# Weight conversions through the weight ring: whole tiles in place of two half-tile staging buffers, and an eighth slot

**Profiler page.** The page is one execution under the profiler, slowest core; times in us unless marked ns, Lnnn a source line. Parts: engine busy times, 40 slices in busy tenths (PEclk is TensorE's granted clock), DMA queues, the critical chain, the costliest instruction groups (busy, mean ns, idle before and its releaser), DMA issues.

```text
span 5204.6 us, 85805 instructions; the slowest of 8 cores (5157.1 to 5204.6 us)
## 1 busy us (share of the span) xinstructions
PE 4827.4 (93%) x29137; PEld 2776.5 (53%) x29137; DVE 2107.6 (40%) x3165; ACT 1629.3 (31%) x2569; POOL 1149.6 (22%) x1083
## 2 busy tenths in 40 slices
PE   5988999999869899899999999999997789999998
PEld 3554555555435555555545655566644335555553
DVE  2226454545454423333222354434455453543422
ACT  2223332423444221222112243423334532332312
POOL 1313131312121212212111231312111231231210
PEclk9999999999989999999999999999998899999999
DMA  9974788877657867767467666766555544534534
GB/s 203 204 175 144 187 219 209 218 191 220 206 159 194 221 187 210 200 193 212 131 193 190 182 189 192 201 184 180 162 185 193 171 141 146 172 127 154 165 103 153
DMA packets 358024, 945.16 MB, mean 182 GB/s; under 512 B 38880, under 2 KB 117088, under 8 KB 350432
## 3 DMA queue, kind: packets, MB, share of 16 engines
q1 hardware_dynamic: 302880, 819.85, 49.4%
q0 software_dynamic: 54720, 119.82, 14.9%
HBM read 858.21 MB, written 201.12 MB: 204 GB/s over the span
## 4 chain that ended last, share of the span: by engine, by line
PE 69%; DMA 14%; DVE 7%; issue 4%; ACT 3%; POOL 1%; SPq 1%; DVEq 0%; ACTq 0%; POOLq 0%
PE ps L964 38%; PE ps L1014 18%; PE ps L1057 5%; DMA wgu_s<-arena 5%; PE ps L1612 4%; DMA arena<-wgu_h 2%; DMA wdn_s<-arena 2%; PE ps L1079 2%; DMA arena<-wgu_s 2%; DVE arena L1332 1%; DVE arena L1328 1%; SPq L117 1%; DVE arena L1336 1%; DVE arena L1201 1%; DMA arena<-fS 1%
## 5 line engine op out<-in xcount | busy, mean ns | idle before, releaser
L964 PE MATMUL ps<-arena 128*128 128x384 bf16 (+2 forms) x15136 | 2627.2, 335 | 107.1 <-DMA arena<-wgu_s 37.0
L964 PEld LDWEIGHTS ps<-arena 128*128 128x128 bf16 x15136 | 1483.7, 99 | 1203.1 <-issue 159.3
L1014 PE MATMUL ps<-arena 128*128 128x384 bf16 (+2 forms) x7568 | 1353.7, 341 | 28.4 <-ACT arena L1298 11.7
L975 DVE TENSOR_TENSOR arena<-arena,ps 128x384 bf16<-128x384 bf16 (+2 forms) x946 | 532.3, 569 | 1804.6 <-PE ps L964 1373.6
L1014 PEld LDWEIGHTS ps<-arena 128*128 128x128 bf16 x7568 | 755.0, 100 | 603.7 <-issue 64.0
L973 ACT ACTIVATE arena<-ps 128x384 bf16<-128x384 f32 (+2 forms) x946 | 468.5, 501 | 1507.4 <-PE ps L964 1405.1
L874 POOL TENSOR_TENSOR arena<-arena 128x768 f32<-128x768 f32 (+2 forms) x287 | 504.6, 1758 | 1194.0 <-ACT arena L872 1162.1
L872 ACT ACTIVATE arena<-arena 128x768 f32<-128x768 f32 (+1 forms) x287 | 228.3, 795 | 903.7 <-DVE arena L1021 517.6
L1021 DVE SCALAR_TENSOR_TENSOR arena<-ps,arena 128x384 f32<-128x384 f32 (+2 forms) x344 | 215.9, 630 | 608.7 <-PE ps L1014 519.2
L924 POOL TENSOR_SCALAR arena<-arena 128x768 bf16<-128x768 f32 (+2 forms) x252 | 267.4, 1061 | 575.7 <-DVE arena L917 549.0
L917 DVE TENSOR_TENSOR arena<-arena 128x768 f32<-128x768 f32 (+2 forms) x296 | 296.1, 1007 | 91.7 <-POOL arena L924 66.8
(11 more groups left out here) (116 smaller groups left out, 2476.8 us busy)
## 6 DMA issues: line engine op xcount, KB each, us to landing
arena<-wgu_s SPq DMA_DIRECT2D x506, 512.0 KB, 4.7
arena<-wdn_s SPq DMA_DIRECT2D x368, 352.0 KB, 3.6
arena<-wmod_h POOLq DMA_DIRECT2D x72, 512.0 KB, 9.4
hB<-arena SPq DMA_DIRECT2D x24, 1536.0 KB, 9.6
arena<-hB SPq DMA_DIRECT2D x24, 1536.0 KB, 10.4
arena<-win_s SPq DMA_DIRECT2D x66, 512.0 KB, 4.5
arena<-wgu_h POOLq DMA_DIRECT2D x132, 256.0 KB, 6.2
wgu_s<-arena SPq DMA_DIRECT2D x132, 256.0 KB, 5.3
```

The lines of the kernel that those rows point to most:

```text
L964: ins = e.matmul(ps[:, 0:n], ap[:, kc * 256 + u * 128:kc * 256 + u * 128 + 128], NT[nx][:, kc, off:off + n], start=(kc == 0), stop=(kc == ...
L975: P.op("dve", lambda e: e.tensor_tensor(hid[:, j, off:off + n], sg[q][:, 0:n], PS[banks[1]][:, 0:n], ALU.mult), reads=[R_sg[q], R_ps[banks ...
L1014: ins = e.matmul(ps[:, 0:n], ap[:, jj * 128:jj * 128 + 128], hid[:, j, off:off + n], start=(j == 0), stop=(j == JC - 1))
```

**Starting point.**

| what | value |
|---|---|
| time, median of 3 runs | 5196.2 us (lowest 5188.27) |
| profiled execution: its own time / span of the slowest core | 5206.26 us / 5204.6 us |
| busy: PE / DVE / ACT / POOL | 4827.4 / 2107.6 / 1629.3 / 1149.6 us |
| granted TensorE clock, mean of each core | 0.963 to 0.974 |
| float32 gate-up half tile, GpSimd's queue | 132 issues, 256 KB, 6.2 us to landing |
| bf16 store of it, SyncE's queue | 132 issues, 256 KB, 5.3 us to landing |
| load of a converted gate-up tile, SyncE's queue | 506 issues, 512 KB, 4.7 us to landing |
| packets under 2 KB / all DMA packets | 117088 / 358024 |

**Computes.**

```python
def ffn_sublayer(h, mod, k0, g, w_gu, w_down):
    shift, scale, gate = mod[..., k0, :], mod[..., k0 + 1, :], mod[..., k0 + 2, :]
    n = rmsnorm(h, g) * (1 + scale) + shift
    gt, up = jnp.split(n @ w_gu, 2, axis=-1)
    return h + 0.5 * gate * ((jax.nn.silu(gt) * up) @ w_down)
...
    for l in range(DEPTH):                      # DEPTH = 2
        mod = adaln(c, w_mod[l], b_mod[l])
        h = ffn_sublayer(h, mod, 0, ...)        # and the same for the 256 context tokens
        ...                                     # w_in, three token mixers, w_out
        h = mix_out(h, mod, y_lru, ga, u, v, f, gmlp_ws[l], gmlp_bs[l], w_out[l])
        h = ffn_sublayer(h, mod, 6, ...)
    return rmsnorm(h, final_norm_g)
```

**Patch.** A conversion becomes a tile of the ring: its float32 load goes into a ring slot in its turn (GpSimd's queue), and when its turn comes it is stored to scratch from that slot (SyncE's queue) and released; the slot's next load then waits for that store. One conversion is now a whole tile instead of a half, and the pump runs half as often (every 4th unit instead of 2nd, every 6th instead of 3rd), for the modulation tiles too, which were whole before. The two staging tiles are gone, and the ring has eight slots. The stores use the semaphore of their slot.

```diff
-RING = 7
+RING = 8
...
-    stg = [A.alloc([1024], BF16)[0] for _ in range(2)]
...
+            elif k == "cv":
+                f, n = (wout_h[key[2], key[3]], 1536) if key[1] == "wo" else scratch_of(key[1:])[1:]
+                P.dma("pool", ap[:, 0:n], f, writes=[res], key=res.name)
...
-        def cv_flush():
-            if cv["pend"] is not None:
-                q, dst, n, res, grp = cv["pend"]
-                P.dma("sp", dst, stg[q][:, 0:n], reads=[R_stg[q]], writes=[res], key=f"cvs{q}", group=grp)
-                cv["pend"] = None
-
-        def convert(src, dst, n, res, grp):
-
-            cv_flush()
-            q = cv["n"] % 2
-            cv["n"] += 1
-            P.dma("pool", stg[q][:, 0:n], src, writes=[R_stg[q]], key=f"cvl{q}")
-            cv["pend"] = (q, dst, n, res, grp)
...
+        def convert(key):
+
+            tt, ap, res = acquire(("cv",) + key)
+            if key[0] == "wo":
+                dst, n = wout_s[key[1]][key[2]][:, 0:1536], 1536
+            else:
+                dst, _, n = scratch_of(key)
+            P.dma("sp", dst, ap[:, 0:n], reads=[res], writes=[scr(key)], key="so" + res.name)
+            ring.release(tt)
...
         def precast(key):
-            s, f, n = scratch_of(key)
-            return halves(f, s, n, key)
+            return [lambda: convert(key)]
...
-                    slow_bg += mod_steps(0, 5, 6) + precast_wo(0) + mod_steps(0, 6, 9) + precast_ffn(1) + [cv_flush]
+                    slow_bg += mod_steps(0, 5, 6) + precast_wo(0) + mod_steps(0, 6, 9) + precast_ffn(1)
...
-                every = 2 if l == 0 else 3
+                every = 4 if l == 0 else 6
...
-                run(with_pump(units, 2), bg)
+                run(with_pump(units, 4), bg)
...
-                run(with_pump(du, 2), bgd)
+                run(with_pump(du, 4), bgd)
```

More of the change, by code:

```diff
@@ L548, in program @@
         R_HL = Res("HL")
-        R_stg = [Res("stg0"), Res("stg1")]
         R_l0 = [Res("thr0"), Res("thi0"), Res("S0")]
@@ L660, in acquire @@
             return t, ap, res
-        cv = {"n": 0, "pend": None}
-        def cv_flush():
-            if cv["pend"] is not None:
-                q, dst, n, res, grp = cv["pend"]
-                P.dma("sp", dst, stg[q][:, 0:n], reads=[R_stg[q]], writes=[res], key=f"cvs{q}", group=grp)
-                cv["pend"] = None
-        def convert(src, dst, n, res, grp):
-            cv_flush()
-            q = cv["n"] % 2
-            cv["n"] += 1
-            P.dma("pool", stg[q][:, 0:n], src, writes=[R_stg[q]], key=f"cvl{q}")
-            cv["pend"] = (q, dst, n, res, grp)
-        def halves(src, dst, n, key):
-            m = n // 2
-            return [lambda a=a: convert(src[:, a:a + m], dst[:, a:a + m], m, scr(key), key) for a in (0, m)]
+        def convert(key):
[6 more added lines that the diff above has]
+            ring.release(tt)
         def precast(key):
-            s, f, n = scratch_of(key)
-            return halves(f, s, n, key)
+            return [lambda: convert(key)]
         def precast_wo(l):
-            return [x for t in range(4) for x in halves(wout_h[l, t], wout_s[l][t][:, 0:1536], 1536, ("wo", l, t))]
+            return [x for t in range(4) for x in precast(("wo", l, t))]
         def precast_ffn(idx):
@@ L1716, in program @@
                 if l == 0 and i == 2:
-                    slow_bg += mod_steps(0, 5, 6) + precast_wo(0) + mod_steps(0, 6, 9) + precast_ffn(1) + [cv_flush]
+                    slow_bg += mod_steps(0, 5, 6) + precast_wo(0) + mod_steps(0, 6, 9) + precast_ffn(1)
                 if l == 1 and i == 0:
-                    slow_bg += precast_wo(1) + precast_ffn(3) + [cv_flush]
-                every = 2 if l == 0 else 3
+                    slow_bg += precast_wo(1) + precast_ffn(3)
+                every = 4 if l == 0 else 6
                 units = with_pump(units, every)
@@ L1885, in program @@
                         slow_bg += precast(("wi", 1, t))
-                    slow_bg += precast_ffn(2) + [cv_flush]
-                run(with_pump(units, 2), bg)
+                    slow_bg += precast_ffn(2)
+                run(with_pump(units, 4), bg)
                 bgd = []
```

**After the run.** New time over old: 0.9908, so faster.

The changed kernel takes 5147.82 us (median of four runs; 5140.4 us the lowest) against 5192.24 us for the kernel before in the same comparison: ratio 0.9908, 95% interval 0.9885 to 0.993, so it is 0.9% faster. The profiled execution took 5140.4 us, its slowest core 5138.9 us.

The account below looks back on a forecast made before the run. The prediction took TensorE to bound the kernel, busy 4827.4 of 5204.6 us, so only idle time could move. Its sum was 5196 - 36 + 15 = 5175 us, range 5115 to 5230.

Parts of the forecast that it names:

- thinner prefetch: Gate-up: conversions hold about a third of the slots, so eight carry some five useful tiles instead of seven; part of 15 us.
- The queues pay heavily for the staging tiles: GpSimd's queue waits 579.1 + 416.5 us for stores, SyncE's 455.1 + 340.7 plus 343.3 for float32 loads; most goes.
- A third of 107.5 us: TensorE's waits for weights, normalization and gating total 107.5 us at most; a third taken as gained, about 36 us.
- The list: TensorE's waits: weights 37.0, 5.1 and 9.8 us (gate-up, down, output projection); GpSimd's normalization and gating 27.2 and 28.4.
- I count 15 us: Loss forecast for fewer useful tiles and store holds during gate-up, plus leftover conversions before layer 1: 15 us together.
- the burst at the layer's end: About eight conversions left undone by layer 0 go at once ahead of layer 1's first gate-up tiles; part of 15 us.
- Each store makes the loads late, 5460 us: Rival: late float32 loads make TensorE wait about 2 us at some 130 conversions; 5460 us; slower by over 2%: 0.06.

**Why the prediction was right, and where its reasons were wrong.**

The time (5148 us against a forecast of 5175, range 5115 to 5230) and the direction were right. The sum was not: a gain of 36 us less a loss of 15 us was forecast; by stage (mean of cores 4 to 7, in the profiled executions) the gain is 97 us in layer 0 up to the fourth block of its second FFN, and 44 us of it are given back by the end of layer 1's first block. Both terms were put at little more than a third of their size, and one error hid part of the other: that the total came within 27 us is in part luck.

**The main cause of the gain: conversion stores hold SyncE's queue for less time.** The program waits for the highest value issued on a semaphore, and all conversion stores of before shared two, so a weight load behind a store waited until that store had landed, whichever tile it was for. In the third and fourth blocks of layer 0's second FFN the queue waited 318.4 of 441 us for the stores of 61 half tiles, and TensorE was idle for 42.0 us (core 5). With the store semaphores alone raised from two to sixteen, and staging tiles, half tiles and seven slots kept, these waits fell to 37.5 us, the two blocks from 228.8 and 211.7 us to 208.1 and 193.3, and the kernel took 5156.9 us, against 5182.7 to 5195.5 us in four runs of the kernel before on the same chip (5236.9 us in a fifth, with a clock of 0.96 on one die).

The changed kernel shortens the same waits in another way. Its stores use their slots' own semaphores, but the slot's reload stands next in the queue and waits for the store even so (in block four 12 waits after 13 stores); only there is one store for a whole tile instead of two for its halves. Its conversions also come later, because the modulation tiles ahead of them are pumped half as often: its third block has no conversion at all, and is short for that reason. So what the cheaper conversions are worth is not seen in blocks three and four but in blocks four to six, against the kernel before with nothing changed but its modulation tiles at half rate, which runs about as many conversions there (76 half tiles stored, 35 whole tiles in the changed kernel, core 5):

| kernel | SyncE's waits for stores in blocks four and five, core 5 | length of blocks four to six, mean of cores 4 to 7 |
|---|---|---|
| before, modulation tiles at half rate | 327.3 of 433.0 us | 569.7 us |
| the changed kernel with seven slots | 207.5 of 397.8 us | 517.6 us |
| the changed kernel | 170.1 of 385.6 us | 505.4 us |
| before, half rate and sixteen store semaphores | 30.5 of 387.2 us | 502.7 us |

The change to the conversions is worth 52 us there without the eighth slot; where the store waits nearly vanish and nothing else changes, it is 67 us. That it is the whole tile which does it in the changed kernel, and not the slots' own semaphores or the float32 load issued a ring ahead, is argued from the count of waits; no kernel changed one of these alone.

**The second cause: modulation tiles at half rate.** Pumped every second unit before, they took a ring slot beside each gate-up tile. At half rate, and nothing else changed, the second block fell from 217.5 to 203.8 us, as in the changed kernel, the first from 425.7 to 412.3, and the third from 228.8 to 200.3. Alone this gives no time (5191.6 us), since the conversions come later and cost as much there; with the sixteen semaphores as well the kernel took 5118.6 to 5120.7 us. Whether the tiles cost their slots or their DMA traffic was not tried apart.

**The eighth slot: half of the net gain or more.** The forecast counted it only as part of a thinner prefetch. The seven stages from layer 0's second FFN to layer 1's first block, as the parts of the change come in one by one: 1555.6 us before, 1558.1 with modulation tiles at half rate, 1545.4 with the conversions in the ring as well, 1515.9 with the eighth slot as well (the changed kernel). The first FFN's second block is 10 us longer with seven slots (278.7 against 268.9 us, on the two cores without a lowered clock there). Over the whole time, cores 4 to 7 took 5164.3 us in the mean with seven slots, against 5188.5 us for the kernel before on that chip, so 24 us of gain are left; with eight slots it was 52 us on these cores (5173.7 to 5121.4 us).

**"The queues pay heavily for the staging tiles": the wrong cause.** With sixteen semaphores and half-rate modulation tiles the staging tiles stayed, GpSimd still waited 951 us for their stores, and the kernel was 20 to 33 us faster than the changed one. GpSimd's long waits for stores were idle time that cost nothing that shows. And of the 343.3 us in which SyncE's queue waited for float32 loads, 141.4 us lie in the first 540 us, where the first weights arrive without staging; the change left them at 140.2 us.

**"A third of 107.5 us": the term that was mis-sized.** 97 us were won, by all causes together. The list took three groups of TensorE's idle time with the releaser nearest to it. A late queue also came out under other names: in blocks three and four before (core 5), 25.1 us of TensorE's idle time ended with a GpSimd cast, ahead of a group of matmuls that the list left out:

```profile
PE ps L1294 <- POOL arena L1288: 25.1, 3, 15.8
```

15.5 us of it were left with sixteen semaphores, and 1.2 in the changed kernel. And the list was a total of the span, where the stretch of layer 0's second FFN had to be read: idle time in its blocks two to four (length less busy time) went from 54.4 to 2.8 us, mean of cores 4 to 7.

**"I count 15 us" for thinner prefetch and the burst at the layer's end: mis-sized too, 44 us.** Both were there: 10 us in blocks five and six, and 34 us in layer 1's first block (172.0 to 205.6). With the eight left-over conversions spread into that block in place of the burst it took 178.1 us and the kernel 5107.6 to 5111.2 us, so the burst is 27.5 us of it. In the burst, store and reload alternate on SyncE's queue, emitted with no matmul unit between them.

**"Each store makes the loads late, 5460 us": not seen.** The price of a store was forecast well (about 5 us; measured 170.1 us for 28 stores in blocks four and five, 6 us each), but TensorE did not wait 2 us at each: in those two blocks, with 28 conversions, it was idle for 3.8 us (core 5).

That the wait stands in SyncE's queue and not in the DMA is as the Trainium skill has it (DMA: Bandwidth & Descriptors, section "Anatomy of one DMA — SWDGE (gpsimd) path"): DMA engines do not wait on semaphores, the issuing sequencer does. The trace agrees so far as it shows this: in blocks three and four before, SyncE's queue itself stood 318.4 of 441 us at its waits for stores. The same page (section "Why a DMA increments its semaphore by 16 and not by 1") asks for one semaphore for each slot in flight, not one for a stream: where two transfers in flight share one, early completions of the second can fill the count that stands for the first. No run here shows that. It gives this as a rule of correctness; here the form of the wait that this program uses on shared semaphores, for the highest value issued, cost 39 us in two blocks until the stores were spread over sixteen.

**What to carry to other kernels.**

Where a wait goes to the newest value of a shared DMA semaphore, every consumer of an old transfer waits for the newest one: look for an in-order queue whose issues come one to a landing, and spread its stores over more semaphores before rebuilding the buffers (here 5118.6 to 5120.7 us with half-rate modulation tiles, against 5140.4 to 5152.1 us for the rebuild). Anything that takes slots of a weight ring (conversions, modulation tiles) has a rate that the ring can carry, and what is left over at the end must not run in one piece just ahead of the next weights. Where a change moves work in time, compare the stages in which the work runs, not the same place in the program. Read idle time by stage and follow it to the queue that stood still; a long wait on an engine for which nobody waits is worth nothing.

**What was not expected of the hardware.**

On cores 0 to 3 of the kernel before, stretches in which TensorE was never idle show a granted clock below full: core 1, from 3340 to 3554 us, 0.98 with 214.00 us busy of 214.00; the same blocks on cores 4 to 7 had 1.00. The mean clock of the dies was 0.964 and 0.972. The changed kernel shows 0.975 and 0.977, so block lengths were compared on cores 4 to 7. The trace has 243 to 273 us at 0.81 of the full clock on each of cores 0 to 3 of the kernel before, in stretches of 2 to 10 us; on its cores 4 to 7, and on all cores of the changed kernel, it has none.
